# The projection's input block: x times rms first, then one tensor_scalar, a copy and a subtraction

**Profile.** One profiled execution on the slowest core, in us unless ns is written; L12 is line 12 of the kernel. 1 busy time (PEld: TensorE's weight loads), 2 busy tenths in 40 slices (PEclk: granted clock), 3 DMA queues, 4 the chain that ended last, 5 costly groups with the idle time before them and its releaser, 6 DMA issues. The chain is left out here.

```text
span 770.7 us, 12785 instructions; the slowest of 8 cores (763.0 to 770.7 us)
## 1 busy us (share of the span) xinstructions
PE 690.2 (90%) x4931; PEld 608.6 (79%) x4931; DVE 468.8 (61%) x980; ACT 382.9 (50%) x686; POOL 41.8 (5%) x42
## 2 busy tenths in 40 slices
PE   2558999999998999999899999946969999999995
PEld 0038987877787888888788887835959999999995
DVE  0055436868548567595745968875776666644544
ACT  0246634344564555655445555785455566543341
POOL 0200020002011020100201000000000000000000
PEclk9999998999999999999989999967989999999999
DMA  8765523234401413213121130010465665555551
GB/s 248 267 206 156 192 90 100 59 134 55 137 28 56 136 34 129 74 42 137 55 105 61 56 111 1 1 54 1 136 98 153 178 189 172 185 184 175 189 178 71
DMA packets 32311, 89.29 MB, mean 116 GB/s; under 512 B 4251, under 2 KB 12156, under 8 KB 31996
## 3 DMA queue, kind: packets, MB, share of 16 engines
q1 hardware_dynamic: 32252, 88.48, 37.7%
HBM read 86.46 MB, written 2.01 MB: 115 GB/s over the span
## 5 line engine op out<-in xcount | busy, mean ns | idle before, releaser
L1029 DVE TENSOR_TENSOR wring_l<-raw,wring_h 128x1024 fp32r<-128x1024 f32 x85 | 104.1, 1225 | 85.1 <-ACT wring_h L748 84.2
L748 ACT ACTIVATE wring_h<-raw 128x1024 fp32r<-128x1024 f32 x85 | 89.9, 1059 | 111.4 <-PE bank L1346 111.0
L1344 PE MATMUL bank<-h_h,wring_h 128*128 128x264 f32 (+1 forms) x424 | 126.1, 297 | 8.4 <-DVE wring_l L1029 4.2
L1345 PE MATMUL bank<-h_h,wring_l 128*128 128x264 f32 (+1 forms) x424 | 124.1, 293 | 0.0
L1346 PE MATMUL bank<-h_l,wring_h 128*128 128x264 f32 (+1 forms) x424 | 123.9, 292 | 0.0
L1344 PE MATMUL bank<-wres_h,wring_h 128*128 128x264 f32 (+2 forms) x352 | 104.0, 296 | 0.0
L1345 PE MATMUL bank<-wres_h,wring_l 128*128 128x264 f32 (+2 forms) x352 | 102.7, 292 | 0.0
L1346 PE MATMUL bank<-wres_l,wring_h 128*128 128x264 f32 (+2 forms) x352 | 102.6, 291 | 0.0
L1344 PEld LDWEIGHTS bank<-h_h,wring_h 128*128 128x128 f32 x424 | 83.6, 197 | 11.3 <-issue 8.6
L1345 PEld LDWEIGHTS bank<-h_h,wring_l 128*128 128x128 f32 x424 | 83.5, 197 | 0.1
L1346 PEld LDWEIGHTS bank<-h_l,wring_h 128*128 128x128 f32 x424 | 83.5, 197 | 0.0
(11 more groups left out here) (210 smaller groups left out, 1350.0 us busy)
## 6 DMA issues: line engine op xcount, KB each, us to landing
raw<-w_in SPq DMA_DIRECT2D x64, 512.0 KB, 3.5
raw<-w_ada_in SPq DMA_DIRECT2D x44, 512.0 KB, 4.3
raw<-w_strips_in SPq DMA_DIRECT2D x17, 512.0 KB, 4.4
xin<-x_pre_in SPq DMA_DIRECT2D x7, 1024.0 KB, 5.6
raw<-w_out_in SPq DMA_DIRECT2D x8, 512.0 KB, 3.6
raw<-w_z_in SPq DMA_DIRECT2D x4, 400.0 KB, 4.4
xin<-x_own_in SPq DMA_DIRECT2D x1, 1328.0 KB, 15.2
xin<-x_res_in SPq DMA_DIRECT2D x1, 1056.0 KB, 5.7
```

The costliest lines, as they stand in the source:

```text
L748: act.activation(unit_halves(step)[0], raw[slot][:, 0:n], ACT.Copy).then_inc(w_hi, 1)
L1029: dve.tensor_tensor(lo, raw[slot][:, 0:n], hi.bitcast(F32), ALU.subtract).then_inc(raw_used, 1)
L1344: pe.matmul(out, w[0], x[0], start=first, stop=False)
L1345: pe.matmul(out, w[1], x[0], start=False, stop=False)
```

**Starting point.**

| what | value |
|---|---|
| time, median of 3 runs | 772.44 us (771.17 to 783.17) |
| the profiled execution's own time | 773.59 us |
| its span, slowest core | 770.7 us (the cores: 763.0 to 770.7) |
| TensorE matmul busy | 690.2 us (90%) |
| VectorE busy | 468.8 us (61%) |
| ScalarE busy | 382.9 us (50%) |
| GpSimd busy | 41.8 us (5%) |
| granted TensorE clock, mean of a core | 0.953 to 0.966 |

**Computes.**

```python
def rmsnorm(x, g):
    y = xf * lax.rsqrt(jnp.mean(xf * xf, axis=-1, keepdims=True) + EPS)
    return (y * g.astype(jnp.float32)).astype(x.dtype)
...
    mod = jax.nn.silu(c) @ w_ada + b_ada
    sh1, sc1, g1, sh2, sc2, g2 = jnp.split(mod[:, None, :], 6, axis=-1)
    hn = rmsnorm(x, ln1_g) * (1.0 + sc1) + sh1
    z = hn @ w_in
    (qa, ka, va, lra, ra, gb, xb, qc, kc, vc, bd, cd, xd) = split_cols(z)
```

**Patch.** The product of x and rms becomes an operation of its own, written back to `xin`: for the own block one VectorE tensor_tensor over all 8 groups, ahead of the second `modt`; for each prefix block four GpSimd tensor_tensors of two groups each, in the slot of the second `ssq`, each with an increment of the new semaphore `xr_ok`. `ht` then multiplies by the gain and adds the shift in one tensor_scalar, `hk` on ScalarE is a plain copy to `hi`, and `hk` on VectorE a plain subtraction. For the own block the last two work on all 332 columns at once, where they had one instruction for each of the two column ranges.

```diff
--- before.py
+++ after.py
@@ -157,7 +157,7 @@
         plan += pair(q)
         plan += {3: [("modrow", 0)], 5: [("modt", 0)], 7: [("modrow", 1)]}.get(q, [])
         plan += squares.get(q, [])
-    plan += [("modt", 1)] + [("split",) + m[0:3] for m in OWN_MAIN[0:2]] + [("modfin", 0)]
+    plan += [("xrms", "own"), ("modt", 1)] + [("split",) + m[0:3] for m in OWN_MAIN[0:2]] + [("modfin", 0)]
     for k in range(KT):
         plan += [("ht", "own", k), ("hk", "own", k)]
     plan += [("hk", "own", KT), ("params",)]
@@ -199,6 +199,7 @@
     for i in range(2):
         at(9 + i, ("sq", 0, i), ("sqadd", 0, i))
         at(10 + i, ("ssq", 0, i))
+    at(11, ("xrms", 0))
     for k in range(KT):
         at(12 + k, ("ht", 0, k))
 
@@ -214,7 +215,7 @@
             at(b + 7, ("rgsqrt", g - 1), ("rgscan", g - 1))
         at(b + 1, ("sq", g + 1, 0), ("sqadd", g + 1, 0))
         at(b + 2, ("ssq", g + 1, 0), ("sq", g + 1, 1), ("sqadd", g + 1, 1))
-        at(b + 3, ("ssq", g + 1, 1))
+        at(b + 3, ("ssq", g + 1, 1), ("xrms", g + 1))
         for k in range(KT):
             at(b + 3 + k // 3, ("ht", g + 1, k), ("hk", g + 1, k))
         at(b + 5, ("hk", g + 1, KT))
@@ -420,6 +421,7 @@
         raw_used, mod_done, row_ok, w_hi, w_done, full = sem("raw_used"), sem("mod_done"), sem("row_ok"), sem("w_hi"), sem("w_done"), sem("full")
         evac = {"act": sem("act_evac"), "dve": sem("dve_evac")}
         act_chain, dve_chain, pool_chain, ss_part = sem("act_chain"), sem("dve_chain"), sem("pool_chain"), sem("ss_part")
+        xr_ok = sem("xr_ok")
         mod_zero, silu_c, c8_ok, lam_a, init_ok, mod_ok, scc_out = (
             sem("mod_zero"), sem("silu_c"), sem("c8_ok"), sem("lam_a"), sem("init_ok"), sem("mod_ok"), sem("scc_out"))
         sq_ok, sum_ok, rms_ok, t_ok, hi_ok, lo_ok = (
@@ -697,7 +699,16 @@
                         pool.wait_ge(pool_chain, adds[0])
                 ins.then_inc(sum_ok, 1)
 
-            walk(sqadd=sqadd)
+            def xrms(s):
+
+                if s == "own":
+                    return
+                pool.wait_ge(rms_ok, BLOCK_NO[s] + 1)
+                r = rms[:, 0:BLK].unsqueeze(1).broadcast_to([P, 2, BLK])
+                for k in range(0, KT, 2):
+                    pool.tensor_tensor(xin[:, k:k + 2, 0:BLK], xin[:, k:k + 2, 0:BLK], r, ALU.mult).then_inc(xr_ok, 1)
+
+            walk(sqadd=sqadd, xrms=xrms)
 
         @block.scalar
         def _(act):
@@ -776,10 +787,8 @@
                     act.wait_ge(t_ok, KT * BLOCK_NO[s] + k + 1)
                     if before(s) is not None:
                         act.wait_ge(full, filled(last_use(before(s))))
-                    for x, e, m in mod_ranges(s):
-                        ins = act.activation(halves_of(s)[0][:, k, x:e], xin[:, k, x:e], ACT.Identity,
-                                             bias=modT[:, m, M_SH1 + k:M_SH1 + k + 1])
-                    ins.then_inc(hi_ok, 1)
+                    w = width(s)
+                    act.activation(halves_of(s)[0][:, k, 0:w], xin[:, k, 0:w], ACT.Copy).then_inc(hi_ok, 1)
 
             def strip(name, j, s):
                 step = ("strip", name, j, s)
@@ -1028,23 +1037,28 @@
                     ring_free(dve, step)
                 dve.tensor_tensor(lo, raw[slot][:, 0:n], hi.bitcast(F32), ALU.subtract).then_inc(raw_used, 1)
 
+            def xrms(s):
+
+                if s != "own":
+                    return
+                dve.wait_ge(rms_ok, 1)
+                dve.tensor_tensor(xin[:, :, :], xin[:, :, :], rms[:, :].unsqueeze(1).broadcast_to([P, KT, WIDE]), ALU.mult).then_inc(xr_ok, 1)
+                dve.wait_ge(xr_ok, 1)
+
             def ht(s, k):
-                if k == 0:
-
-                    dve.wait_ge(rms_ok, BLOCK_NO[s] + 1)
+                if s != "own":
+                    dve.wait_ge(xr_ok, 1 + 4 * s + k // 2 + 1)
                 for x, e, m in mod_ranges(s):
-                    ins = stt(xin[:, k, x:e], xin[:, k, x:e], gs1[:, m, k:k + 1], rms[:, x:e], ALU.mult, ALU.mult)
+                    ins = dve.tensor_scalar(xin[:, k, x:e], xin[:, k, x:e], gs1[:, m, k:k + 1], modT[:, m, M_SH1 + k:M_SH1 + k + 1],
+                                            ALU.mult, ALU.add)
                 ins.then_inc(t_ok, 1)
 
             def hk(s, k):
                 n = KT * BLOCK_NO[s]
                 if k:
                     dve.wait_ge(hi_ok, n + k)
-                    hi, lo = halves_of(s)
-                    for x, e, m in mod_ranges(s):
-                        ins = stt(lo[:, k - 1, x:e], xin[:, k - 1, x:e], modT[:, m, M_SH1 + k - 1:M_SH1 + k],
-                                  hi[:, k - 1, x:e].bitcast(F32), ALU.add, ALU.subtract)
-                    ins.then_inc(lo_ok, 1)
+                    (hi, lo), w = halves_of(s), width(s)
+                    dve.tensor_tensor(lo[:, k - 1, 0:w], xin[:, k - 1, 0:w], hi[:, k - 1, 0:w].bitcast(F32), ALU.subtract).then_inc(lo_ok, 1)
 
             def strip(name, j, s):
                 step = ("strip", name, j, s)
@@ -1314,7 +1328,7 @@
                 stt(x1[:, k, :], x1[:, k, :], col(R_FIN, k), rms[:, 0:N], ALU.mult, ALU.mult).then_inc(y_done, 1)
 
             dve.memset(mod_bank[:, :], 0.0).then_inc(mod_zero, 1)
-            walk(params=params, modt=modt, modfin=modfin, split=split, ht=ht, hk=hk, strip=strip, vc=vc, y=y, kd=kd_, u=u, glafin=glafin,
+            walk(params=params, modt=modt, modfin=modfin, split=split, xrms=xrms, ht=ht, hk=hk, strip=strip, vc=vc, y=y, kd=kd_, u=u, glafin=glafin,
                  conv=conv, rgux=rgux, rgu=rgu, rgscan=rgscan, rgsel=rgsel, bmul=bmul, av=av, ofin=ofin, dconv=dconv, dmul=dmul,
                  nmul=nmul, osp=osp, wo=lambda d: residual(("wo", d), M_G1),
                  prj=lambda d, q: residual(("prj", d, 3), M_G2) if q == 3 else None,
```

**After the run.** Slower: a run takes 3.4% more time than it did.

The kernel with the change is slower: 1.0338 times the time before (95% interval 1.0282 to 1.0395), about 26 us more. The profiled run took 797.89 us. The median of its five runs, 814.41 us, is higher because three of them had a die at a lower clock, and every ratio in this document compares undisturbed runs alone.

A forecast was written before the change was run, and what follows sets the result against it. The prediction took TensorE to bound the kernel. From 772.0 us it took 0.4 us for the own block and added about 3 us for prefix blocks (2 times 2 us less 1 us): 774.5 us, range 769.5 to 781.

The forecast's parts named there:

- TensorE bounds the kernel and only its idle time counts: Whole kernel: TensorE is busy 690.2 of 770.7 us, so the change counts only where it idles for the input block.
- the own block's product fits into idle time: Own block: the 2656-column product takes about 3.1 us, ending at about 44.5, in VectorE's gap from 41.3 to 44.6 us.
- the first matmul's chain gets about 0.4 us shorter: Own block, first group: the chain loses one ScalarE and one VectorE instruction, about 0.4 us.
- this was all the gain: Own block: gain of 0.4 us; after the first group TensorE is fed faster than it computes.
- VectorE would stand behind the products: Prefix blocks: VectorE, meeting the first tensor_scalar, stands in order behind four GpSimd products of about 1.3 us each.
- a VectorE instruction can stall until the GpSimd instruction ends: Prefix blocks: a tensor_scalar may stall like the two-column VectorE copy that took 1.08 us instead of 0.17 beside GpSimd.
- the kv copy would come 2 us later: Prefix blocks: kv copy some 2 us later in each; TensorE waits directly in two, costing 2 times 2 us.
- the banks would give slack: Prefix blocks other than the two with direct kv waits: bank slack covers the kv copy's delay of some 2 us.
- Its warning: All seven blocks: TensorE waits the whole GpSimd stretch, some 3 us each net, about 793 us; slower by over 2%: 0.10.

**Why the prediction was wrong.**

The main cause: in most prefix blocks GpSimd's four products hold up four instructions of VectorE that run beside them, gates and often the first tensor_scalar, from 0.41 or 0.42 to some 1.4 us each, at a point where a copy without slack stands behind them. With these products added to the kernel before on tiles that nobody reads, it took 807.1 us, 4.1% more; with the own block's change alone it took 771.44 us, 0.4% less.

- That TensorE bounds the kernel and only its idle time counts: right as far as it went. But a wait of TensorE was priced at its own length. Over six prefix blocks the idle time grew by 20.2 us, and the same 1961 matmuls took 10.2 us more, since after a wait the granted clock fell (0.64 on the mean in the 4.8 us behind a wait of 3.7 us, 1.00 before it, so part of that time ran at 1.2 instead of 2.4 GHz). This term was missing; it is a third of what those blocks lost. The Trainium skill, "TensorE: Matmul & The Clock Gate", Part 1, What's actually happening, says that "the default state is throttled, and activity releases the throttle"; the trace agrees, as the idle time of 3.7 us comes first and the clock of 0.64 after it.
- That the own block's product fits into idle time and the first matmul's chain gets about 0.4 us shorter: right, 2.93 us and 0.5 us. That this was all the gain: too small. With the own block alone changed the kernel took 771.44 us, 3 us less, part of it because TensorE's wait for the next weight halves of VectorE fell from 2.0 to 0.4 us.
- That VectorE would stand behind the products, waiting for them to be ready: wrong. It waited 1.5 us in all over these six blocks (3.5 us over all seven).
- That a VectorE instruction can stall until the GpSimd instruction ends: the right mechanism, drawn from a two-column copy that took 1.08 us beside GpSimd. It was applied to the new tensor_scalar alone. A tensor_scalar did pay in five of the seven blocks (some 1.35 us instead of 0.41), but most of the delay came from the gates' tensor_tensor and scalar_tensor_tensor in front of it, which the change does not touch: some 4 us a block in all, where 2 us were forecast. The Trainium skill, "SBUF — State Buffer", Who interferes with whom, says that a VectorE instruction with two SBUF inputs contends with a GpSimd instruction that reads SBUF; the trace agrees for the gates, which have two, with 1.37 to 1.51 us against 0.42.
- That the kv copy would come 2 us later and cost that in two blocks: mis-sized. It cost 3.6 us in each.
- That in the other blocks the banks would give slack, so that only two of them cost anything: this step failed, and it holds 12.2 of the 20.2 us of added idle time (11.0 us of waits for a ScalarE copy and 1.2 us for a kv copy, all new). ScalarE copies `aT` behind its own steps of the input block, TensorE needs it 0.1 us after it is made, and three waits of 3.7 us arose there. The delay passed from GpSimd to VectorE to ScalarE to TensorE. The prediction looked only for waits that were there before, and a copy that is just in time shows none.
- Its warning, that TensorE would wait in each block for the whole GpSimd stretch, some 3 us, and the time would be 793 us, was nearly what happened: 3.6 or 3.7 us of added wait in five blocks, and about 798 us. At a chance of 0.10 it was valued far too low.

It was the place that made the stall dear. With the steps of the input block one slot later the kernel with all of GpSimd's products took 763.15 us, 1.4% less than before. Without the products, and with the prefix blocks in their old form, it took 762.89 us. That gain is mostly the move: with the own block new and the prefix blocks old, the later slot alone took the time from 771.44 to 762.89 us.

**What to carry to other kernels.**

Before work is moved to GpSimd, list what VectorE executes from SBUF while it will run, and count each at the length of one GpSimd instruction instead of its own (here 1.4 us instead of 0.42, some 1 us more each); then follow the engines in order to the next result that TensorE takes. Slack is read from the time between the end of a result and its use, not from the list of waits: a copy finished 0.1 us before its use is on the path. In this kernel a new wait of several us on TensorE also cost clock afterwards, about half as much again as the waits themselves (10.2 us on 20.2); take such a price from a stretch of the same trace that has such a wait.

**What was not expected of the hardware.**

- Back-to-back GpSimd products of 512 columns and VectorE instructions of 256 columns took turns: in 5.91 us four of each were done, and the VectorE ones took 1.37 to 1.51 us each. They need no data in common: with the products on spare tiles that nobody reads the same four took 1.37 to 1.51 us too.
- Two SBUF inputs are not needed for this. Beside GpSimd a tensor_scalar of 256 columns took 1.35 us instead of 0.41, and a copy of two columns 1.08 us instead of 0.17. The kv copies out of a matmul bank took 0.41 to 0.42 us beside GpSimd's products in the run with the later slot, as long as elsewhere.
- The tensor_scalar of 256 columns with two column operands took 0.408 us on the mean when undisturbed (in the kernel with the products on VectorE) and the tensor_tensor 0.419 us: the form with one tensor input was hardly the shorter one. The scalar_tensor_tensor that it replaced took 0.48 us.
